# Latent projection from raw transposes, with the rows' norm factor applied afterwards

## The chip, the cores and the metric

The kernel runs on one core of a Trainium2 chip. TensorE multiplies, VectorE and ScalarE do elementwise work, GpSimd (POOL) and SyncE (SP) mostly issue transfers. The metric is the device time of one execution in microseconds (us).

## The reference, cut to what matters

One decoder layer in float32: 512 rows (tokens) of 1024, RMS norm, one wide input projection, two attention branches, a gated merge, and a mixture of 32 experts, four per row. The change touches the first lines alone:

```python
def rmsnorm(x, g):
    y = x * lax.rsqrt(jnp.mean(x * x, axis=-1, keepdims=True) + EPS)
    return y * g

xn = rmsnorm(h, norm_attn_g[l])          # 512 x 1024
proj = xn @ w_in[l]                      # 1024 x 7504
dq, dk, dv, sq, ckv, iq, ik, iw, ga, gb = split_cols(proj)
```

`ckv` is the latent part, 256 columns wide. Each row of `xn` is the row of x times one factor (the inverse root of its mean square), times a gain per column. A factor per row can be applied to the row of a product as well as to the row of its input.

## The kernel before, in words

Every engine has its instructions in an order written out by hand, and waits on semaphores between them. Rows are held in four tiles of 128 (`NT`), the 1024 columns in eight blocks of 128 (`KD`).

At the start SyncE loads x in four tiles (`xbuf`), then the latent weights (`ckv`, 1 MB) and two further blocks of weights, into a ring of three slots. ScalarE squares each tile of x as it lands (L1164) and so gets its mean square. VectorE makes the factors of two tiles at a time (`inv_rms`, fourteen small steps in a chain, L1468 to L1474) and scales both tiles in place (L1484). TensorE waits for each scaled tile (`x_norm`) and turns it, eight transposes a tile, one into each of the eight PSUM banks (L767). When a bank holds all four tiles, ScalarE (even blocks, L1167) or VectorE (odd blocks, L1487) copies it to `xnT`, with the gain of its columns, which lie on partitions now.

From `xnT` TensorE makes the latent groups, one for each tile of rows, eight products of 128x256 in plain float32 each (L758, `G_CKV`). The four groups take banks 0, 1, 0, 1 in turn, and ScalarE copies them out to `cbuf` (L1194). Two small products for the bias rows (`rv0`, `rv1`, L777 and L778, banks 6 and 7) follow; VectorE copies them out (L1506, L1507).

The wide projections are done with split operands: a rounded part (`xe_h` of `xnT` by ScalarE L1170, `early_h` of the weights by ScalarE L1176) and the difference (`xe_l` by VectorE L1490, `early_l` by VectorE L1494), three fast products for each pair (L794). The first L794 writes to banks 4 to 7, so it waits for the copies of `rv0` and `rv1` too. ScalarE's order here is: four squares, four evictions to `xnT`, eight copies to `xe_h`, four leads (`early_lead`, L1176), four evictions of the latent groups, then the squares of the latent rows. VectorE's order: factors and scaling, four evictions, eight differences, four rests (L1494), small terms and a cast (L1501, L1505), the two copies L1506 and L1507, then the norm of the latent rows.

Behind this come 64 pieces of L794 (`early_products`) with the index scores between them, the two attentions, the merge and the router, and from about 790 us the 32 experts, split in the same way (L1077), with all their weights read once from memory.

Of the kernel before, what the change touches and what calls it, by code (L numbers as in the profile page):

```python
# [19 lines left out]
ACT = mybir.ActivationFunctionType  # L20
# [7 lines left out]
P = 128  # L28
D = 1024
S = 512  # L30
NT = S // P
KD = D // P
NH = 8
LAT = 256
# [62 lines left out]
def build(nc, a, out):  # L97
    ctx = ExitStack()
    with ctx:  # L99
# [3 lines left out]
        def sem(name):  # L103
            return ctx.enter_context(nc.semaphore(name))
# [13 lines left out]
        def tiles(ap, n):  # L118
            return ap.rearrange("p (a b) -> p a b", a=n)

        def area(at_kb, kb):
            if at_kb >= 176:
                return nc.alloc_sbuf_tensor_at(f"past{at_kb}", [P, kb * KB], F32, offset=arena_at + at_kb * 1024)[:, :]
            return arena[:, at_kb * KB:(at_kb + kb) * KB]
# [6 lines left out]
        xnT = tiles(area(0, 16), KD)  # L131
# [8 lines left out]
        iqT = tiles(area(64, 16), NH)  # L140
        khT = tiles(area(64, 16), NH)
        xbuf = tiles(area(80, 16), NT)
        vh = tiles(area(80, 16), NT)
        ydT = tiles(area(96, 16), NH)
        ysT = tiles(area(16, 16), NH)
# [50 lines left out]
        cbuf = tiles(work[:, 0:4 * KB], NT)  # L196
# [21 lines left out]
        stat = sb("stat", 64)  # L218
# [71 lines left out]
            sem(n) for n in ("dbst_cast", "dbst_ready", "grep_ready", "gst_cast", "dbraw_in"))  # L290
        wring_in = [sem(f"wring{i}_in") for i in range(NW)]
        act_step, dve_step, pool_step = sem("act_step"), sem("dve_step"), sem("pool_step")
        x_sq, x_norm, c_sq, c_norm = sem("x_sq"), sem("x_norm"), sem("c_sq"), sem("c_norm")
        identb_ready, tok_ready = sem("identb_ready"), sem("tok_ready")
        y_zero = sem("y_zero")
# [46 lines left out]
        def plan(key, b):  # L342
            uses[key] = (b, count[b])
            count[b] += 1
# [13 lines left out]

        for k in range(KD):
            plan(("xT", k), (2 + k) % 8)  # L360
        plan("rv0", 6)
        plan("rv1", 7)
        G_CKV = [("ckv", t) for t in range(NT)]
# [79 lines left out]
        def filled(eng, key):  # L443

            b, n = uses[key]
            eng.wait_ge(full[b], n + 1)
            return bank[b]

        def taken(eng, key):

            b, n = uses[key]
            eng.wait_ge(free[b], n + 1)

        def free_of(key):
            return free[uses[key][0]]
# [151 lines left out]
        def _(pool):  # L607
# [15 lines left out]
            pool.tensor_copy(tok_i[:, :], con[:, C_TOK:C_TOK + NT]).then_inc(tok_ready, 1)  # L623


            pool.wait_ge(mask_row, 3)
            taken(pool, "rv0")
            taken(pool, "rv1")
            pool.dma_start(rv_d, rvec[:, :]).then_inc(rvec_out, 16)
# [96 lines left out]
        def _(pe):  # L726
# [24 lines left out]
            def by_token(keys, chunk, src, cols=512, c0=0, width=512, t0=0):  # L751

                chunk_in(chunk)
                w = chunk_view(chunk, width)
                for t, key in enumerate(keys, t0):
                    o = empty(key)
                    for k in range(KD):
                        ins = pe.matmul(o[:, 0:cols], src[:, k, t * P:(t + 1) * P], w[:, k, c0:c0 + cols], start=(k == 0), stop=(k == KD - 1))  # L758
                    ins.then_inc(full_of(key), 1)
# [1 line left out]

            pe.wait_ge(const_in, 16)
            for t in range(NT):
                pe.wait_ge(x_norm, t + 1)
                for k in range(KD):
                    o = bank[uses["xT", k][0]]
                    ins = pe.transpose(o[:, t * P:(t + 1) * P], xbuf[:, t, k * P:(k + 1) * P], ident)  # L767
                    if t == NT - 1:
                        ins.then_inc(full_of(("xT", k)), 1)

            for k in range(KD):
                taken(pe, ("xT", k))
            by_token(G_CKV, "ckv", xnT, cols=LAT, width=LAT)

            pe.wait_ge(small_in, 16 * 6)
            pe.wait_ge(mask_row, 1)
# [382 lines left out]
        def _(act):  # L1159
# [4 lines left out]
                act.activation(area(16 + 4 * t, 4), xbuf[:, t, :], ACT.Square, accum_out=stat[:, t:t + 1]).then_inc(x_sq, 1)  # L1164
            act.wait_ge(gain_in, 16 * 3)
            for k in range(0, KD, 2):
                act.activation(xnT[:, k, :], filled(act, ("xT", k)), ACT.Copy, scale=gcols[:, k:k + 1]).then_inc(free_of(("xT", k)), 1)  # L1167
            for k in range(KD):
                taken(act, ("xT", k))
                act.activation(xe_h[:, k, :], xnT[:, k, :], ACT.Copy).then_inc(xeh_ready, 1)  # L1170
            def early_lead(p):
                act.wait_ge(wring_in[CH.index(EARLY[p // KD]) % NW], chunk_count(EARLY[p // KD]))
# [17 lines left out]

            for p in range(ERING):
                early_lead(p)
            for key in G_CKV:
                act.activation(cbuf[:, key[1], :], filled(act, key)[:, 0:LAT], ACT.Copy).then_inc(free_of(key), 1)  # L1194
            act.wait_ge(lam_dot, 2)
            act.activation(lam[:, 0:2], lam[:, 0:2], ACT.Exp).then_inc(lam_exp, 1)
            for t in range(NT):
                taken(act, G_CKV[t])
                act.activation(area(48 + t, 1), cbuf[:, t, :], ACT.Square, accum_out=stat[:, 8 + t:9 + t]).then_inc(c_sq, 1)
            act.wait_ge(mask_row, 3)  # L1200
            act.dma_start(y_d[ZROW:ZROW + 1, :], zeros[0:1, 0:D]).then_inc(y_out, 16)
            act.wait_ge(zero_out, 16)

# [251 lines left out]
        def _(dve):  # L1455
# [21 lines left out]
            dve.memset(tabx[NB:NB + 1, :], MASK).then_inc(mask_row, 1)  # L1477
            dve.memset(carrier[:, :], 0.0).then_inc(mask_row, 1)
            dve.memset(zeros, 0.0).then_inc(mask_row, 1)
            for t0 in range(0, NT, 2):  # L1480
                dve.wait_ge(x_sq, t0 + 2)
                inv_rms(stat[:, t0:t0 + 2], 2, D, t0)
                for t in range(t0, t0 + 2):
                    dve.tensor_scalar(xbuf[:, t, :], xbuf[:, t, :], s_rs[:, t:t + 1], None, ALU.mult).then_inc(x_norm, 1)  # L1484
            dve.wait_ge(gain_in, 16 * 3)
            for k in range(1, KD, 2):
                dve.tensor_scalar(xnT[:, k, :], filled(dve, ("xT", k)), gcols[:, k:k + 1], None, ALU.mult).then_inc(free_of(("xT", k)), 1)  # L1487
            for k in range(KD):
                dve.wait_ge(xeh_ready, k + 1)
                dve.tensor_tensor(xe_l[:, k, :], xnT[:, k, :], xe_h[:, k, :].bitcast(F32), ALU.subtract).then_inc(xel_ready, 1)  # L1490
# [439 lines left out]
```

## Time and profile before

| | |
|---|---|
| median of 3 runs | 1944.85 us (1944.3 to 1947.39) |
| the profiled execution | 1944.18 us |
| its span, first to last instruction | 1942.2 us |
| mean granted clock of TensorE | 0.98 |
| busy in the span: TensorE, VectorE, ScalarE | 1853.1, 1517.7, 1162.6 us |
| read from memory / written | 492.79 / 34.68 MB |

The span and all rows are of the one profiled execution. Busy time is the time in which an engine had an instruction running. The granted clock is given as a share of full speed, 2.4 GHz; the lower level is 0.50, 1.2 GHz. In a timeline, rows of like instructions are drawn together (x64: 64 records); a plain float32 product of TensorE leaves two records. What stands behind `<-` in brackets is the instruction that ended the idle time.

### The profile page before, as it was taken

The numbers are of one execution on the slowest core, as the hardware profiler recorded it, in microseconds if no ns is written. First come the engines' busy times: TensorE is split into PE (matmuls) and PEld (weight loads), VectorE is DVE, ScalarE is ACT, GpSimd is POOL, SyncE is SP. The second block draws the span as 40 slices with busy tenths as digits, with TensorE's granted clock in tenths as the row PEclk, the third lists the DMA queues.
The fourth block names the chain that finished last, engine by engine and source line by source line (L and its number), as shares of the span: only waits on it lengthen the run. The fifth ranks groups of instructions, "written<-read, shape, count | busy, mean of one in ns | idle before, by whom it ended". The sixth has DMA issues, their size and how long they took to land.

```text
span 1942.2 us, 25365 instructions
## 1 busy us (share of the span) xinstructions
PE 1853.1 (95%) x8376; PEld 1443.6 (74%) x8380; DVE 1517.7 (78%) x2042; ACT 1162.6 (60%) x1243; POOL 162.6 (8%) x181
## 2 busy tenths in 40 slices
PE   6989989999899998999999999999999999999995
PEld 5866574446788886788888888888888888888883
DVE  5233397887643457999999999999999999999996
ACT  4333324444653324677777777777777777777772
POOL 2000000000000013200000010000000100000014
PEclk9989999999999997999999999999999999999998
DMA  7821213002123345999999999999999999999977
GB/s 224 332 87 62 69 59 115 1 5 84 44 89 126 130 139 168 380 410 395 379 385 387 387 385 377 386 394 376 385 390 382 389 376 389 388 378 390 387 266 274
DMA packets 153111, 522.93 MB, mean 269 GB/s; under 512 B 12348, under 2 KB 17628, under 8 KB 151939
## 3 DMA queue, kind: packets, MB, share of 16 engines
q1 hardware_dynamic: 134208, 454.65, 62.1%
q0 software_dynamic: 14096, 50.70, 7.3%
q10 hardware_dynamic: 4754, 16.92, 2.1%
q8 instruction: 29, 0.48, 0.1%
q14 instruction: 24, 0.19, 0.0%
HBM read 492.79 MB, written 34.68 MB: 272 GB/s over the span
## 4 chain that ended last, share of the span: by engine, by line
PE 56%; DVE 1%; POOL 1%; DMA 1%; issue 0%; ACT 0%; DVEq 0%; ACTq 0%; POOLq 0%
PE psum L1077 52%; PE psum L1083 1%; PE psum L1058 1%; PE psum L1065 1%; POOL arena L712 1%; DMA arena<-y_d,slot_a 0%; DVE arena L1880 0%; DVE arena L1904 0%; DVE arena L1886 0%; DMA y_d<-arena 0%; DVE arena L1892 0%; POOL carrier L664 0%; DVE wl L1778 0%; DVEq L99 0%; ACT ptb L1451 0%
## 5 line engine op out<-in xcount | busy, mean ns | idle before, releaser
L1778 DVE TENSOR_TENSOR wl<-arena,wh 128x2048 fp32r<-128x2048 f32 x384 | 867.5, 2286 | 61.6 <-ACT wh L1380 59.9
L1380 ACT ACTIVATE wh<-arena 128x2048 fp32r<-128x2048 f32 x384 | 732.9, 1918 | 207.5 <-PE psum L1077 187.8
L1077 PE MATMUL psum<-wh,xgh 128*128 128x512 f32 x1024 | 334.8, 408 | 1.0 <-DVE wl L1778 1.0
L1077 PE MATMUL psum<-wl,xgh 128*128 128x512 f32 x1024 | 316.9, 391 | 0.0
L1077 PE MATMUL psum<-wh,xgl 128*128 128x512 f32 x1024 | 315.9, 390 | 0.0
L1077 PEld LDWEIGHTS psum<-wl,xgh 128*128 128x128 f32 x1024 | 192.5, 188 | 41.5
L1077 PEld LDWEIGHTS psum<-wh,xgl 128*128 128x128 f32 x1024 | 192.4, 188 | 41.4
L1077 PEld LDWEIGHTS psum<-wh,xgh 128*128 128x128 f32 x1024 | 188.0, 189 | 41.3 <-DVE wl L1778 1.1
L1077 PE MATMUL psum<-wh,hTh 128*128 128x512 f32 x512 | 161.1, 396 | 3.2 <-issue 1.7
L1077 PE MATMUL psum<-wl,hTh 128*128 128x512 f32 x512 | 158.4, 391 | 0.0
L1077 PE MATMUL psum<-wh,hTl 128*128 128x512 f32 x512 | 157.8, 389 | 0.0
L1646 DVE TENSOR_TENSOR piece_l<-arena,piece_h 128x1024 fp32r<-128x1024 f32 x36 | 44.0, 1225 | 102.0 <-ACT piece_h L1312 102.0
L1077 PEld LDWEIGHTS psum<-wh,hTl 128*128 128x128 f32 x512 | 96.1, 188 | 20.8
L1077 PEld LDWEIGHTS psum<-wl,hTh 128*128 128x128 f32 x512 | 96.1, 188 | 20.6
L1077 PEld LDWEIGHTS psum<-wh,hTh 128*128 128x128 f32 x512 | 93.6, 188 | 21.2 <-issue 3.8
L664 POOL TENSOR_TENSOR carrier<-carrier 1x1 f32<-1x1 f32 x37 | 35.9, 971 | 793.9 <-PE psum L1058 761.5
L794 PE MATMUL psum<-xe_h,early_h 128*128 128x512 f32 x192 | 80.6, 420 | 12.7 <-ACT arena L1188 9.5
L1312 ACT ACTIVATE piece_h<-arena 128x1024 fp32r<-128x1024 f32 x36 | 37.9, 1057 | 84.7 <-PE psum L947 79.1
L1553 DVE SCALAR_TENSOR_TENSOR work<-ptb,arena,work 128x256 f32<-128x256 f32 (+2 forms) x45 | 27.8, 619 | 76.5 <-ACT ptb L1242 75.0
L1494 DVE TENSOR_TENSOR early_l<-arena,early_h 128x512 fp32r<-128x512 f32 x64 | 43.5, 688 | 53.0 <-ACT early_h L1176 52.4
L1242 ACT ACTIVATE ptb<-psum 128x256 f32<-128x256 f32 (+2 forms) x48 | 21.9, 490 | 92.7 <-PE psum L827 92.7
L794 PE MATMUL psum<-xe_h,early_l 128*128 128x512 f32 x192 | 76.9, 401 | 0.0
(306 smaller groups left out, 2727.5 us busy)
## 6 DMA issues: line engine op xcount, KB each, us to landing
arena<-in_w_gate_up_dram SPq DMA_DIRECT2D x256, 1024.0 KB, 7.6
arena<-in_w_down_dram SPq DMA_DIRECT2D x128, 1024.0 KB, 7.6
arena<-in_w_in_dram SPq DMA_DIRECT2D x14, 2048.0 KB, 8.0
y_d<-arena ACTq DMA_DIRECT2D x32, 512.0 KB
y_d<-arena POOLq DMA_DIRECT2D x8, 1024.0 KB, 12.7
skew_d<-rv_d POOLq DMA_DIRECT2D x1, 5120.0 KB, 24.2
arena<-skew_d POOLq DMA_DIRECT2D x2, 2048.0 KB, 9.3
arena<-in_w_branch_diff_dram SPq DMA_DIRECT2D x2, 2048.0 KB, 8.3
```

The source lines that it names most:

```text
L664: pool.tensor_tensor(carrier[:, 1:2], carrier[:, 0:1], carrier[:, 0:1], ALU.add).then_inc(carried, 1)
L712: pool.indirect_dma_start(yg[NK * t + k], None, y_d, bass.IndirectOffsetOnAxis(ap=slot_a[:, t, k:k + 1], axis=0)).then_inc(yg_in[NK * t + ...
L794: ins = pe.matmul(o[i], lhs, rhs, start=(k == 0 and w is wh_ and x is xe_h), stop=(k == KD - 1 and w is wl_))
L1058: ins = pe.transpose(bank[7][:, k * P:(k + 1) * P], xg[:, c:c + P], ident)
L1077: ins = pe.matmul(bank[b + q], x[:, k0 + k, :], w[:, k, q * 512:(q + 1) * 512], start=(first and k == 0 and x is xh and w is h), stop=(las ...
L1242: act.activation(PT[m % 2][:, 0:n], filled(act, key)[:, 0:n], ACT.Relu).then_inc(free_of(key), 1)
L1312: act.activation(h, tiles(late_ring[m % 2], KD)[:, PK * q:PK * q + PK, :], ACT.Copy).then_inc(piece_h_ready, 1)
L1380: act.activation(wh[slot_of(i, pos, NSP)], raw[r], ACT.Copy).then_inc(wh_ready, 1)
L1494: dve.tensor_tensor(early_l(p), chunk_view(EARLY[p // KD])[:, p % KD, :], early_h(p).bitcast(F32), ALU.subtract).then_inc(early_l_ready, 1)
L1553: ins = dve.scalar_tensor_tensor(out=topacc[t], in0=r, scalar=w, in1=topacc[t], op0=ALU.mult, op1=ALU.add)
L1646: dve.tensor_tensor(l, tiles(late_ring[m % 2], KD)[:, PK * q:PK * q + PK, :], h.bitcast(F32), ALU.subtract).then_inc(piece_l_ready, 1)
L1778: dve.tensor_tensor(wl[r], raw[r], wh[slot_of(i, pos, NSP)].bitcast(F32), ALU.subtract).then_inc(wl_ready, 1)
```

## The change

The tiles of x are no longer scaled. TensorE turns them as they land, and the evictions, with the gain, go to a new buffer `xgT` (16 KB a partition). The latent groups are made from `xgT`; the row's factor is applied by ScalarE when it copies the latent result out (`scale=` on L1194). For all other users the normalised `xnT` is still needed. Its factors lie along the free axis there, so they are spread over the partitions by TensorE: VectorE multiplies the identity by the factors of each tile (four diagonal matrices, `rs_diag`), TensorE multiplies a matrix of ones by each of the four (a new group `rsb`, bank 6, between latent groups 0 and 1), and VectorE multiplies the eight blocks of `xgT` by that PSUM row into `xnT`. ScalarE's `xe_h` copies wait for these one by one (`xn_ready`).

```diff
--- before.py
+++ after.py
@@ -140,6 +140,9 @@
         iqT = tiles(area(64, 16), NH)
         khT = tiles(area(64, 16), NH)
         xbuf = tiles(area(80, 16), NT)
+        xgT = tiles(area(96, 16), KD)
+        rs_diag = [area(44, 2)[:, i * P:(i + 1) * P] for i in range(NT)]
+        ones_x = area(46, 1)[:, 0:P]
         vh = tiles(area(80, 16), NT)
         ydT = tiles(area(96, 16), NH)
         ysT = tiles(area(16, 16), NH)
@@ -290,6 +293,7 @@
             sem(n) for n in ("dbst_cast", "dbst_ready", "grep_ready", "gst_cast", "dbraw_in"))
         wring_in = [sem(f"wring{i}_in") for i in range(NW)]
         act_step, dve_step, pool_step = sem("act_step"), sem("dve_step"), sem("pool_step")
+        xn_ready = sem("xn_ready")
         x_sq, x_norm, c_sq, c_norm = sem("x_sq"), sem("x_norm"), sem("c_sq"), sem("c_norm")
         identb_ready, tok_ready = sem("identb_ready"), sem("tok_ready")
         y_zero = sem("y_zero")
@@ -358,6 +362,7 @@
 
         for k in range(KD):
             plan(("xT", k), (2 + k) % 8)
+        plan("rsb", 6)
         plan("rv0", 6)
         plan("rv1", 7)
         G_CKV = [("ckv", t) for t in range(NT)]
@@ -623,7 +628,7 @@
             pool.tensor_copy(tok_i[:, :], con[:, C_TOK:C_TOK + NT]).then_inc(tok_ready, 1)
 
 
-            pool.wait_ge(mask_row, 3)
+            pool.wait_ge(mask_row, 4)
             taken(pool, "rv0")
             taken(pool, "rv1")
             pool.dma_start(rv_d, rvec[:, :]).then_inc(rvec_out, 16)
@@ -761,7 +766,7 @@
 
             pe.wait_ge(const_in, 16)
             for t in range(NT):
-                pe.wait_ge(x_norm, t + 1)
+                pe.wait_ge(x_in[t], 16)
                 for k in range(KD):
                     o = bank[uses["xT", k][0]]
                     ins = pe.transpose(o[:, t * P:(t + 1) * P], xbuf[:, t, k * P:(k + 1) * P], ident)
@@ -770,7 +775,14 @@
 
             for k in range(KD):
                 taken(pe, ("xT", k))
-            by_token(G_CKV, "ckv", xnT, cols=LAT, width=LAT)
+            by_token(G_CKV[:1], "ckv", xgT, cols=LAT, width=LAT)
+            pe.wait_ge(mask_row, 4)
+            pe.wait_ge(x_norm, NT)
+            o = empty("rsb")
+            for t in range(NT):
+                ins = pe.matmul(o[:, t * P:(t + 1) * P], ones_x, rs_diag[t], start=True, stop=True)
+            ins.then_inc(full_of("rsb"), 1)
+            by_token(G_CKV[1:], "ckv", xgT, cols=LAT, width=LAT, t0=1)
 
             pe.wait_ge(small_in, 16 * 6)
             pe.wait_ge(mask_row, 1)
@@ -1164,9 +1176,12 @@
                 act.activation(area(16 + 4 * t, 4), xbuf[:, t, :], ACT.Square, accum_out=stat[:, t:t + 1]).then_inc(x_sq, 1)
             act.wait_ge(gain_in, 16 * 3)
             for k in range(0, KD, 2):
-                act.activation(xnT[:, k, :], filled(act, ("xT", k)), ACT.Copy, scale=gcols[:, k:k + 1]).then_inc(free_of(("xT", k)), 1)
+                act.activation(xgT[:, k, :], filled(act, ("xT", k)), ACT.Copy, scale=gcols[:, k:k + 1]).then_inc(free_of(("xT", k)), 1)
             for k in range(KD):
-                taken(act, ("xT", k))
+                if k < KD - 1:
+                    act.wait_ge(xn_ready, k + 1)
+                else:
+                    taken(act, "rsb")
                 act.activation(xe_h[:, k, :], xnT[:, k, :], ACT.Copy).then_inc(xeh_ready, 1)
             def early_lead(p):
                 act.wait_ge(wring_in[CH.index(EARLY[p // KD]) % NW], chunk_count(EARLY[p // KD]))
@@ -1190,14 +1205,15 @@
 
             for p in range(ERING):
                 early_lead(p)
+            act.wait_ge(x_norm, NT)
             for key in G_CKV:
-                act.activation(cbuf[:, key[1], :], filled(act, key)[:, 0:LAT], ACT.Copy).then_inc(free_of(key), 1)
+                act.activation(cbuf[:, key[1], :], filled(act, key)[:, 0:LAT], ACT.Copy, scale=stat[:, 36 + key[1]:37 + key[1]]).then_inc(free_of(key), 1)
             act.wait_ge(lam_dot, 2)
             act.activation(lam[:, 0:2], lam[:, 0:2], ACT.Exp).then_inc(lam_exp, 1)
             for t in range(NT):
                 taken(act, G_CKV[t])
                 act.activation(area(48 + t, 1), cbuf[:, t, :], ACT.Square, accum_out=stat[:, 8 + t:9 + t]).then_inc(c_sq, 1)
-            act.wait_ge(mask_row, 3)
+            act.wait_ge(mask_row, 4)
             act.dma_start(y_d[ZROW:ZROW + 1, :], zeros[0:1, 0:D]).then_inc(y_out, 16)
             act.wait_ge(zero_out, 16)
 
@@ -1477,14 +1493,24 @@
             dve.memset(tabx[NB:NB + 1, :], MASK).then_inc(mask_row, 1)
             dve.memset(carrier[:, :], 0.0).then_inc(mask_row, 1)
             dve.memset(zeros, 0.0).then_inc(mask_row, 1)
-            for t0 in range(0, NT, 2):
-                dve.wait_ge(x_sq, t0 + 2)
-                inv_rms(stat[:, t0:t0 + 2], 2, D, t0)
-                for t in range(t0, t0 + 2):
-                    dve.tensor_scalar(xbuf[:, t, :], xbuf[:, t, :], s_rs[:, t:t + 1], None, ALU.mult).then_inc(x_norm, 1)
+            dve.memset(ones_x, 1.0).then_inc(mask_row, 1)
+            dve.wait_ge(x_sq, 2)
+            inv_rms(stat[:, 0:2], 2, D, 0)
             dve.wait_ge(gain_in, 16 * 3)
             for k in range(1, KD, 2):
-                dve.tensor_scalar(xnT[:, k, :], filled(dve, ("xT", k)), gcols[:, k:k + 1], None, ALU.mult).then_inc(free_of(("xT", k)), 1)
+                dve.tensor_scalar(xgT[:, k, :], filled(dve, ("xT", k)), gcols[:, k:k + 1], None, ALU.mult).then_inc(free_of(("xT", k)), 1)
+            dve.wait_ge(x_sq, NT)
+            inv_rms(stat[:, 2:4], 2, D, 2)
+            dve.wait_ge(const_in, 16)
+            for t in range(NT):
+                dve.tensor_scalar(rs_diag[t], ident, s_rs[:, t:t + 1], None, ALU.mult).then_inc(x_norm, 1)
+            rs_rows = filled(dve, "rsb")
+            for k in range(KD):
+                taken(dve, ("xT", k))
+                ins = dve.tensor_tensor(xnT[:, k, :], xgT[:, k, :], rs_rows, ALU.mult)
+                ins.then_inc(xn_ready if k < KD - 1 else free_of("rsb"), 1)
+            dve.wait_ge(xn_ready, KD - 1)
+            taken(dve, "rsb")
             for k in range(KD):
                 dve.wait_ge(xeh_ready, k + 1)
                 dve.tensor_tensor(xe_l[:, k, :], xnT[:, k, :], xe_h[:, k, :].bitcast(F32), ALU.subtract).then_inc(xel_ready, 1)
```

## Rows read from the trace of the kernel before

**Rows 1.** The page: the chain that ended last, by engine.
```profile
PE 56%; DVE 1%; POOL 1%; DMA 1%; issue 0%; ACT 0%; DVEq 0%; ACTq 0%; POOLq 0%
```

**Rows 2.** Windows: us; busy PE, PEld, DVE, ACT, POOL; granted clock; DMA share; GB/s.
```profile
20.70:24.00 3.30, 3.30 (x9) 2.65 (x10) 3.30 (x6) 3.30 (x7) 0.00 (x0) 0.56 1.04 374
38.60:90.00 51.40, 51.40 (x218) 40.05 (x218) 17.31 (x34) 20.06 (x25) 5.75 (x10) 1.00 0.90 330
800.00:1900.00 1100.00, 1100.00 (x5092) 899.82 (x5091) 1030.62 (x717) 830.94 (x589) 93.28 (x99) 1.00 0.99 381
```

**Rows 3.** Waits of TensorE, 38 to 790 us: total, times, longest.
```profile
PE psum L794 <- ACT arena L1188: 9.5, 3, 3.4
PE psum L1023 <- DVE arena L1738: 4.8, 2, 4.0
```

**Rows 4.** Timeline of TensorE from 0: start, duration, instruction, idle before.
```profile
11.08 3.48 PE L767 MATMUL psum<-con,arena 128*128 128x128 f32 x16 [11.08 <-DVE arena L1484]
16.18 1.97 PE L767 MATMUL psum<-con,arena 128*128 128x128 f32 x16 [1.62 <-DVE arena L1484]
20.70 15.74 PE L758 MATMUL psum<-arena 128*128 128x256 f32 x64 [2.55 <-DVE arena L1487]
36.37 1.03 PE L777 MATMUL psum<-arena 33*16 33x512 f32 x2
38.56 0.47 PE L794 MATMUL psum<-xe_h,early_h 128*128 128x512 f32 x1 [0.95 <-DVE arena L1507]
```

**Rows 5.** Timeline of ScalarE from 0.
```profile
11.40 1.06 ACT L1164 ACTIVATE arena<-arena 128x1024 f32<-128x1024 f32 x1 [1.23 <-DMA arena<-in_x_dram]
17.49 2.42 ACT L1167 ACTIVATE arena<-psum,gcols 128x512 f32<-128x512 f32 x4 [4.94 <-PE psum L767]
19.79 4.27 ACT L1170 ACTIVATE xe_h<-arena 128x512 fp32r<-128x512 f32 x8
25.30 2.19 ACT L1176 ACTIVATE early_h<-arena 128x512 fp32r<-128x512 f32 x4 [1.24 <-DMA arena<-in_w_in_dram]
27.40 0.36 ACT L1194 ACTIVATE work<-psum 128x256 f32<-128x256 f32 x1
29.57 0.38 ACT L1194 ACTIVATE work<-psum 128x256 f32<-128x256 f32 x1 [1.80 <-PE psum L758]
36.47 0.38 ACT L1194 ACTIVATE work<-psum 128x256 f32<-128x256 f32 x1 [3.07 <-PE psum L758]
```

**Rows 6.** Timeline of VectorE from 0.
```profile
12.58 0.17 DVE L1468 TENSOR_SCALAR stat<-stat 128x2 f32<-128x2 f32 x1 [0.98 <-ACT arena L1164]
15.38 1.42 DVE L1484 TENSOR_SCALAR arena<-arena,stat 128x1024 f32<-128x1024 f32 x2
17.61 2.73 DVE L1487 TENSOR_SCALAR arena<-psum,gcols 128x512 f32<-128x512 f32 x4 [0.82 <-PE psum L767]
20.46 4.91 DVE L1490 TENSOR_TENSOR xe_l<-arena,xe_h 128x512 fp32r<-128x512 f32 x8
25.96 2.50 DVE L1494 TENSOR_TENSOR early_l<-arena,early_h 128x512 fp32r<-128x512 f32 x4 [0.60 <-ACT early_h L1176]
28.91 0.23 DVE L1505 CAST identb<-con 128x128 bf16<-128x128 f32 x1
```

**Rows 7.** Groups by line of VectorE, 600 to 720 us: busy us, mean ns.
```profile
L1672 DVE TENSOR_TENSOR arena<-psum,arena 128x512 f32<-128x512 f32 x4 | 2.5, 682 | 0.0
```

**Rows 8.** Timeline of SyncE at 2.7 us.
```profile
2.73 0.63 SPq L542 DMA_DIRECT2D arena<-in_w_in_dram  x1
```

**Rows 9.** DMA view, issues at 2.7 us: KB each, us to landing.
```profile
arena<-in_w_in_dram SPq DMA_DIRECT2D x1, 1024.0 KB, 13.1
```

**Rows 10.** Windows round a wait of TensorE at 133.5 us.
```profile
133.40:136.50 3.10, 0.14 (x3) 0.06 (x1) 0.97 (x2) 2.90 (x7) 0.00 (x0) 1.00 0.00 0
137.40:140.70 3.30, 3.30 (x10) 2.55 (x8) 0.05 (x1) 0.00 (x0) 0.00 (x0) 0.52 0.00 0
140.70:144.00 3.30, 3.30 (x14) 2.28 (x13) 1.18 (x2) 0.91 (x2) 0.00 (x0) 1.00 0.00 0
```

## What the change does to the time

> **What bounds the kernel now.** First the chain that ended last on the page: what it could follow of the span lies almost wholly on TensorE, 56 of some 60% [rows 1]. That is a sum over stages, so the table by stretches comes next. In the expert stage (800 to 1900 us) TensorE is busy in every microsecond, at a granted clock of 1.00; from 38.6 to 90 us it is busy for 51.40 of 51.40 [rows 2]. Between these two the waits of TensorE are for ScalarE and VectorE, 4.0 us for a router step and the like, and for work that itself waited for TensorE [rows 3]. No transfer with a time of its own ends a wait of TensorE there. So whatever moves the start of the first split product (L794), at 38.56 us, moves the end by as much. The question is one number: where does 38.56 go?
>
> The timeline of the first 40 us says what holds that start today. TensorE does 32 transposes, then at 20.70 the 64 records of the latent projection, then two small products, then L794, after a last wait of 0.95 for VectorE's copy L1507 [rows 4]. The latent groups follow each other with ScalarE's evictions from 29.57 to 36.47, two steps of 3.45 [rows 5]; so the last three groups take 3.45 each and end (at issue) at 36.37, and the first took 20.70 to 36.37 less 3 x 3.45 = 26.02, or 5.32. It is the longer one because the granted clock was 0.56 of full from 20.70 to 24.00, the lower of the two levels, 1.2 GHz, for nearly all of it, after a wait of 2.55 [rows 2, 4]. From the end of the groups to L794 it is 38.56 - 36.37 = 2.19.
>
> **The change part by part.**
>
> *Start of the transposes.* They no longer wait for the factors and the scaling L1484 (two of the four in 1.42, removed from VectorE, [rows 6]), only for the tiles of x. ScalarE's squares wait for the same tiles, and the last of the four starts at 11.40 [rows 5]. Eight transposes a tile take 8 x 3.48/16 = 1.74 by the first sixteen, or 8 x 1.97/16 = 0.99 by the second [rows 4]. So the last tile is turned at 12.4 to 13.2. ScalarE is free at 12.55 and its four evictions take 2.42 [rows 5]: 15.0. VectorE's four take 2.73 [rows 6], from about 12: 14.8.
>
> *Start of the latent projection.* Its weights are issued at 2.73 and land 13.1 later, at 15.83 [rows 8, 9]. That is now the later of the two: start 15.9 instead of 20.70, 4.8 earlier. If nothing else changed this would be the gain.
>
> *First group.* 5.3, as it took before, to 21.2. The ends are 3.45 (full clock throughout) and 6.90 (half throughout). I take 5.3, since again the group begins after a gap, now 2.7 to 3.5.
>
> *Factors and diagonals.* VectorE, after its evictions, does the second chain of fourteen small steps (12.58 to 15.38, 2.8, [rows 6]): 15.0 to 17.8. The four diagonals are 128x128; the nearest row, the cast of 128x128, is 0.23 [rows 6], so 0.9 at most, to 18.7. The group on TensorE runs to 21.2, so this is hidden, by 2.5; with a first group of 3.45 still by 0.6. The added memset of ones is beside the loading of x.
>
> *Broadcast product.* Four of 128 columns in plain float32. A latent product of 256 columns is two records (64 for 32), so four here are eight records of 128 columns, at 0.123 to 0.218 by the transposes: 1.0 to 1.7. I take 1.0, and 0.2 until VectorE has it (two records of 512 columns at the latent records' pace, 3.45/16 for 256, would take 0.86, and the row of L777 says 1.03): 22.4. All of it is on the path.
>
> *Eight scalings of VectorE* (PSUM and SBUF in, 128x512). L1672 has that form, four in 2.5 [rows 7]: eight in 5.0, on the path, to 27.4. ScalarE's rounded copies follow one by one; the last starts at 27.4 and takes 4.27/8 = 0.53 [rows 5].
>
> *The wait that takes the old one's place.* On ScalarE the eviction of latent group 0 stands behind those eight copies and behind four leads (L1176), in order. The leads take 25.30 to 27.40, 2.10, and the eviction 0.36 [rows 5]. So bank 0 comes free at 27.4 + 0.53 + 2.10 + 0.36 = 30.4. Groups 0 and 2 share bank 0. Group 1 follows the broadcast, 22.2 to 25.65, and then TensorE stands 4.75 us for bank 0. Before, the same eviction was out at 27.76, ahead of the end of group 1 (29.5), and cost nothing. The copies of x were then long done, since they needed no broadcast.
>
> *Groups 2 and 3.* From 30.4, 6.90 at full clock. After a wait of 3.0 at 133.5 to 136.5 the clock was 0.52 until 140.7, and then 1.00 again [rows 10]; after the 2.55 ahead of 20.70 likewise. Each fall holds about 3.4 us at half speed, that is a loss of 1.7. A wait of 4.75 should bring one: 30.4 + 6.9 + 1.8 = 39.1. The ends are no fall (37.3) and half speed throughout (44.2).
>
> *The rest.* Small products and copies of their results as before, 2.19: L794 at 41.3. VectorE's own work hides behind this: 27.4 + 4.91 for the eight differences + 3.18 for the four rests, the small terms and the cast (25.96 to 29.14) = 35.5 [rows 6]. The scale operand on ScalarE's eviction costs under 0.1 (four evictions with one take 2.42, eight copies without 4.27, [rows 5]): nothing. What SP issues next (the loads behind the latent group) is asked for 2.7 later, but L794 needs it only after sixteen pieces.
>
> **The sum.** Group 2 began at 20.70 + 5.32 + 3.45 = 29.47; now it begins at 15.9 + 5.3 (group 0) + 1.2 (broadcast) + 5.0 (scalings) + 3.0 (last copy, leads, eviction) = 30.4, 0.9 later. The clock adds 1.8: +2.7. The profiled execution was 1944.18 with a span of 1942.2, so 2.0 lies around the span; the sum on it gives 1946.9. The median of the runs shown is 0.67 above it: 1947.5.
>
> **A rule against the trace.** The first sixteen transposes go at 0.218 each and the second sixteen, in which nothing but transposes ran before, at 0.123 [rows 4]: the array ran at half and then at full speed (the granted clock is printed as 1.00 at both, so here the pace is the witness). The Trainium skill, "TensorE: Matmul & The Clock Gate", Part 4, says that transposes do not count as work that raises the clock. By the trace they do. By the rule the earlier transposes would all be slow and the first latent group too, 6.9 instead of 5.3, which is the first rival below.
>
> **Rivals.**
>
> 1. *The first group wholly at half speed*, because the transposes end at 12.4 to 13.2 and TensorE stands until 15.9: +1.6, and a broadcast at half speed, +0.7 at most; if the second fall is longer too, up to +1. L794 at 42.9 to 44.6, +4.3 to +6.0: 1949 to 1951. For it: two gaps of 2.5 and 3.0 each brought a fall [rows 4, 10]. Against it: the clock from 20.70 to 24.00 was 0.56 and not 0.50 [rows 2], so a group can begin at full clock before the fall.
>
> 2. *The other side: the clock never falls.* The early transposes keep it up over the gap, the first group takes 3.45 (-1.9), the last two 6.9 (-1.8): L794 at 37.6, -1.0: 1943.9. It needs both; with one alone the result is +0.8 to +0.9 (1945.7). Against it: a wait of 4.75 is longer than both that brought a fall.
>
> 3. *The bank wait is not there* (ScalarE ahead of the order that I read). Then VectorE is the bound: 35.5, and 1.16 for its two copies and the way to L794 (37.40 to 38.56, [rows 4]): 36.7, -1.9: 1942.9. Against it: the order of ScalarE's instructions in the program.
>
> 4. *Later falls move.* Before 790 us the granted clock falls several times, as at 137; the stages keep their length only if the same gaps bring the same falls. One more or less is 1.7 either way: 1949.2 or 1945.8.
>
> **Chances.** A measurement of this kernel can tell about 0.2%, 3.9 us, from no change. The forecast with its own range of +1.5 to +3.9 has 0.50. One fall fewer (+0.5 to +1.5) 0.15. Rival 1 0.20, rivals 2 and 3 together 0.08, rival 4 beyond these 0.07. Slower by over 3.9: rival 1 but for its lower edge, and a part of 4, 0.21. Faster by over 3.9: only several moved falls on top of rival 2 or 3, 0.03. The same: 0.76. The range leaves out a tenth on either side: 1943.5 (rival 2's 1943.9 and the like) to 1950.5 (most of rival 1).
>
> **What would show it.** In the timeline after: transposes long before 11; L758 starting at 15.9; broadcast near 21; eight scalings of VectorE of 0.62 each; ScalarE's eviction of group 0 at 30.0, and TensorE waiting over 4 us in L758 for that eviction; granted clock at half just after; L794 at 41.3. Wrong would be a wait of TensorE on VectorE rather than ScalarE ahead of group 2, L794 before 38.5, or L794 as said with an end that does not follow it, for then the stages between have slack that I do not see.

## The result and the profile after

The changed kernel takes 1951.83 us in the median of 7 executions (1948.46 to 1953.31), beside 1945.24 for the kernel before (7 executions, 1941.87 to 1947.39): ratio 1.0028, 95% interval 1.0018 to 1.0038. It is slower. Timed twice more, beside 29 and 25 executions of the kernel before, it gave 1.0036 (1.0022 to 1.0050) and 1.0026 (1.0016 to 1.0037). The forecast was 1947.5, range 1943.5 to 1950.5, and no measurable change as the likeliest outcome. That was wrong: the sum had the right direction, but its 2.7 us stand against 6.6 between the medians and 5.4 by the ratio.

The profiled execution of the changed kernel has a span of 1946.0 against 1942.2, and L794 (now L806) in it starts 2.8 us later. Here is its timeline of TensorE; the columns are start, duration, instruction, and the idle time before with what ended it. It answers to [rows 4].

```profile
5.25 3.68 PE L772 MATMUL psum<-con,arena 128*128 128x128 f32 x16 [5.25 <-DMA con<-in_consts_dram]
9.34 1.25 PE L772 MATMUL psum<-con,arena 128*128 128x128 f32 x8 [0.41 <-DMA arena<-in_x_dram]
11.52 1.09 PE L772 MATMUL psum<-con,arena 128*128 128x128 f32 x8 [0.93 <-DMA arena<-in_x_dram]
16.23 5.38 PE L763 MATMUL psum<-arena 128*128 128x256 f32 x16 [3.61 <-DMA arena<-in_w_in_dram]
21.44 1.05 PE L783 MATMUL psum<-arena 128*128 128x128 f32 x8
22.33 3.62 PE L763 MATMUL psum<-arena 128*128 128x256 f32 x16
30.56 8.66 PE L763 MATMUL psum<-arena 128*128 128x256 f32 x32 [4.61 <-ACT work L1210]
39.15 1.03 PE L789 MATMUL psum<-arena 33*16 33x512 f32 x2
41.35 0.47 PE L806 MATMUL psum<-xe_h,early_h 128*128 128x512 f32 x1 [0.95 <-DVE arena L1533]
```

The whole mechanism can be seen in it. The transposes start at 5.25 and stand for tiles of x alone. The first latent group waits 3.61 for its weights. After group 1 TensorE waits 4.61 for L1210, ScalarE's eviction of group 0, and both waits are followed by a stretch in which the same work takes longer (5.38 for sixteen records, against 3.62). The timelines of VectorE and ScalarE show who is on the path in between; they answer to [rows 5, 6].

```profile
17.52 0.87 DVE L1506 TENSOR_SCALAR arena<-con,stat 128x128 f32<-128x128 f32 x4
22.53 4.87 DVE L1510 TENSOR_TENSOR arena<-arena,psum 128x512 f32<-128x512 f32 x8 [4.14 <-PE psum L783]
```

```profile
23.25 4.81 ACT L1185 ACTIVATE xe_h<-arena 128x512 fp32r<-128x512 f32 x8 [8.30 <-DVE arena L1510]
27.97 2.17 ACT L1191 ACTIVATE early_h<-arena 128x512 fp32r<-128x512 f32 x4
30.05 0.81 ACT L1210 ACTIVATE work<-psum,stat 128x256 f32<-128x256 f32 x2
```

The windows of the same trace (length, busy time of the engines, granted clock, share and rate of the transfers) show the two falls of the clock, to its lower level of 1.2 GHz for most of 16.2 to 20 and of 30.5 to 34, each after a wait.

```profile
16.20:20.00 3.80, 3.77 (x10) 3.06 (x11) 1.95 (x11) 0.00 (x0) 0.00 (x0) 0.55 1.02 232
26.00:30.50 4.50, 0.00 (x0) 0.00 (x0) 4.41 (x8) 4.50 (x10) 0.00 (x0) 0.97 0.74 275
30.50:34.00 3.50, 3.44 (x9) 2.84 (x10) 3.50 (x7) 0.37 (x2) 0.00 (x0) 0.56 0.02 5
34.00:39.00 5.00, 5.00 (x25) 4.26 (x23) 1.41 (x7) 0.47 (x1) 0.00 (x0) 1.00 0.00 0
```

### The profile page after: what moved, and what is told of

Its sections match the earlier page's. It is cut to its first block, busy times and chain, and to the rows that moved or that the text cites. A ratio compares the mean times of both kernels' runs of the same rounds, so it can differ in the third digit from the quotient of the medians.

```text
span 1946.0 us, 25400 instructions
## 1 busy us (share of the span) xinstructions
PE 1855.4 (95%) x8388; PEld 1445.7 (74%) x8388; DVE 1520.0 (78%) x2051; ACT 1163.0 (60%) x1243; POOL 163.1 (8%) x181
## 4 chain that ended last, share of the span: by engine, by line
PE 57%; DVE 1%; DMA 1%; issue 0%; ACT 0%; DVEq 0%; POOL 0%; ACTq 0%; POOLq 0%
PE psum L1089 53%; PE psum L1070 1%; PE psum L1095 1%; PE psum L1077 1%; DMA y_d<-arena 0%; DMA arena<-y_d,slot_b 0%; DVE arena L1912 0%; DVE arena L1930 0%; DVE wl L1804 0%; DVE arena L1918 0%; DVEq L99 0%; ACT ptb L1467 0%; ACT arena L1416 0%; POOL carrier L669 0%; DVE arena L1855 0%
## 5 line engine op out<-in xcount | busy, mean ns | idle before, releaser
L806 PE MATMUL psum<-xe_h,early_h 128*128 128x512 f32 x192 | 81.0, 422 | 12.7 <-ACT arena L1203 9.5
L806 PE MATMUL psum<-xe_h,early_l 128*128 128x512 f32 x192 | 77.3, 402 | 0.0
```

The source lines that it names most:

```text
L806: ins = pe.matmul(o[i], lhs, rhs, start=(k == 0 and w is wh_ and x is xe_h), stop=(k == KD - 1 and w is wl_))
```

## The experiments

Two theories stood after that. Theory A: the change costs the later start of L794 and nothing else; what the median shows beyond that is where the clock falls, which differs from execution to execution. Theory B: there is a second price somewhere behind L794. All ratios below are against the kernel before on the same chip, with 95% intervals.

### The kernel before against itself, and the changed kernel again

> The kernel before, unchanged, timed against itself: what the measurement can tell, and a second trace of it. Ratio 1.000. Theory A (the change costs only the later start of L794, +2.8 us, and what lies beyond it in the median is where the clock of TensorE happens to fall in the later stages): the stretches at the lower clock lie elsewhere than in the first trace, their sum differs by some us, and single executions spread over 5 us. Theory B (the change has a second price of its own of 2 to 4 us behind L794): the pattern of the first trace comes back and the spread is small.

Measured: 1.0001 (0.9991 to 1.0011), 12 executions from 1942.3 to 1948.98; L794 at 37.75 instead of 38.56. Here and below L794 stands for the first split product, whatever its line in the variant.

> The changed kernel again, for a second trace. Both theories: L794 starts at 41.3 to 41.4, 2.8 later than before. Theory A: the median is above that of the kernel before by 2.8 to 5, and the stages from 42 us to the experts differ from the first trace only where the clock fell. Theory B: 5 to 7 us above, with one stage longer by 2 to 4 in both traces.

Measured: 1.0036 (1.0022 to 1.0050), L794 at 43.46, 2.1 later than both theories had it. The timeline of TensorE of this second trace:

```profile
17.02 5.24 PE L763 MATMUL psum<-arena 128*128 128x256 f32 x16 [4.96 <-DMA arena<-in_w_in_dram]
31.21 10.12 PE L763 MATMUL psum<-arena 128*128 128x256 f32 x32 [4.61 <-ACT work L1210]
43.46 0.47 PE L806 MATMUL psum<-xe_h,early_h 128*128 128x512 f32 x1 [0.95 <-DVE arena L1533]
```

and its windows:

```profile
30.50:37.40 6.90, 6.18 (x15) 4.94 (x16) 5.57 (x14) 1.02 (x3) 0.00 (x0) 0.51 0.01 3
37.40:41.00 3.60, 3.60 (x19) 3.12 (x17) 0.00 (x0) 0.47 (x1) 0.00 (x0) 1.00 0.00 0
```

The same 4.61 us of waiting, but the lower clock now holds from 30.5 to 37.4, and groups 2 and 3 take 10.12 instead of 8.66. So the price of that wait isn't one number.

> The changed kernel a third time, for the spread of its start: latent weights landing 13 to 15 after their issue, one fall ahead of group 0 and one ahead of group 2, each of 3.4 or 6.8 us, L794 between 41.3 and 43.5, and 5 to 7 us slower than before.

Measured: 1.0026 (1.0016 to 1.0037), L794 at 42.31. L794 starts at 41.35, 43.46 and 42.31 in the three traces of the changed kernel (mean 42.4) and at 38.56 and 37.75 in the two of the kernel before (38.2): 4.2 us later in the mean, where the forecast had 2.7. The three ratios stand for 5.4, 7.0 and 5.1 us. Their intervals are 3.5 to 7.4, 4.3 to 9.7 and 3.1 to 7.2 us; 4.2 lies in two of them and just under the third.

### A later start of L794 alone

```diff
-            by_token(G_CKV, "ckv", xnT, cols=LAT, width=LAT)
+            by_token(G_CKV[:3], "ckv", xnT, cols=LAT, width=LAT)
+            o, w = empty(G_CKV[3]), chunk_view("ckv", LAT)
+            for k in range(6):
+                pe.matmul(o[:, 0:LAT], xnT[:, k, 3 * P:4 * P], w[:, k, 0:LAT], start=(k == 0), stop=(k == 5))
+            by_token(G_CKV[3:], "ckv", xnT, cols=LAT, width=LAT, t0=3)
```

> The kernel before, with six more products of 128x256 in its last latent group (their result is overwritten by the group itself): TensorE works 6 x 0.43 = 2.6 us longer ahead of L794, without any wait. L794 at 41.1. Theory A: the end moves by 2.6, give or take what moved falls of the clock add, so about 2 to 5 us slower, as the changed kernel. Theory B: 2.6 and no more, since only the changed kernel has the second price.

Measured: 1.0020 (1.0010 to 1.0029), L794 at 40.47 and not at 41.1. In microseconds the ratio is +3.9, from 1.9 to 5.6, for 2.6 put in. The end follows the start, as both theories have it; the interval holds 2.6, so it doesn't tell whether moved falls add anything. The timeline shows something that neither theory had:

```profile
19.95 7.14 PE L758 MATMUL psum<-arena 128*128 128x256 f32 x32 [2.54 <-DVE arena L1491]
28.58 3.72 PE L758 MATMUL psum<-arena 128*128 128x256 f32 x16 [1.49 <-ACT work L1198]
26.07 2.19 ACT L1180 ACTIVATE early_h<-arena 128x512 fp32r<-128x512 f32 x4 [2.76 <-DMA arena<-in_w_in_dram]
28.17 0.63 ACT L1198 ACTIVATE work<-psum 128x256 f32<-128x256 f32 x2
```

Up to group 1 this is the kernel before. The same wait as there, 2.54, brought no fall this time: groups 0 and 1 took 7.14, full speed. But then TensorE waited 1.49 for bank 0, since ScalarE's leads, which stand ahead of the eviction, had themselves waited for their weights until 26.07. So the kernel before has the wait for bank 0 too, behind the slow first group, and it can hide that fall. An estimate: group 2 begins 0.4 after the eviction of group 0 has started (28.17, 28.58). By that the fall costs 1.7 in `before` (eviction at 27.40 [rows 5], group 2 at 29.5), 0.6 in `b_again` (27.60, 28.6) and would have cost 0.1 here. In the changed kernel the scalings, the copies and the eviction all hang on the end of group 0, and a slow first group is paid in full.

### The wait for bank 0 taken away

```diff
-        plan_groups(G_CKV)
+        for key in G_CKV:
+            plan(key, key[1])
```

> The changed kernel with the four latent groups in four banks (0 to 3) instead of two, so that groups 2 and 3 don't wait for ScalarE's eviction of groups 0 and 1; nothing else. If the wait for bank 0 is the price: TensorE's groups end at 32.8 without a pause, the second fall of the clock ahead of 34 us is gone, VectorE becomes the bound with its differences and rests to 35.5, and L794 starts at 36.7, 1.9 earlier than before and 4.6 earlier than in the changed kernel. TensorE then waits 2.9 us ahead of L794, and a fall there would cost up to 1.7. In all 0 to 2 us faster than before. The rival, that ScalarE's order itself is the bound (its evictions last), gives L794 at about 39 to 41.

Measured: 1.0005 (0.9997 to 1.0014). Timeline of TensorE, and its windows after L794 has started:

```profile
16.20 6.56 PE L764 MATMUL psum<-arena 128*128 128x256 f32 x16 [3.86 <-DMA arena<-in_w_in_dram]
23.49 10.53 PE L764 MATMUL psum<-arena 128*128 128x256 f32 x48
37.67 0.47 PE L807 MATMUL psum<-xe_h,early_h 128*128 128x512 f32 x1 [2.48 <-DVE arena L1534]
```

```profile
39.00:42.50 3.50, 3.50 (x10) 2.72 (x9) 3.12 (x15) 0.49 (x1) 1.04 (x1) 0.51 0.20 59
42.50:50.00 7.50, 7.50 (x34) 6.18 (x33) 4.88 (x6) 3.21 (x4) 0.00 (x0) 1.00 1.03 335
```

The three other groups run through, 3.5 each, and L794 starts at 37.67 after a wait for VectorE's copy, 4.7 earlier than in the mean of the changed kernel. So the shared bank was what let ScalarE's order hold up TensorE, and VectorE is next, as the prediction's third rival had it (36.7, with a first group of 5.3; here it took 6.56). But the wait has only moved: 2.48 ahead of L794 brings a fall at 39, which costs 1.7 again. No gain over the kernel before.

### The waits filled, so that the clock stays up

```diff
+            def fill(n):
+                for _ in range(n):
+                    pe.matmul(bank[2][:, 0:LAT], ident, con[:, 0:LAT], start=True, stop=True)
...
-            by_token(G_CKV[1:], "ckv", xgT, cols=LAT, width=LAT, t0=1)
+            by_token(G_CKV[1:2], "ckv", xgT, cols=LAT, width=LAT, t0=1)
+            fill(10)
+            by_token(G_CKV[2:], "ckv", xgT, cols=LAT, width=LAT, t0=2)
```

> The changed kernel with ten products of 128x256 (the identity by itself, into a bank that is free, results unused) between latent groups 1 and 2: TensorE works through 4.3 of the 4.6 us that it waits for bank 0. Theory A (the price beyond the first 2.8 us is the clock: the wait brings a fall of 3.4 or 6.8 us at the lower level, and which of the two differs from execution to execution): no fall after 30 us, groups 2 and 3 take 6.9, L794 at 39.5 to 40 instead of 41.4 to 43.5, 2 to 3.5 us faster than the changed kernel, 2 to 3 slower than before. Theory B (the fall costs nothing, the bank wait and something behind L794 are all): as the changed kernel, 1.0028 to 1.0036 of before.

Measured: 1.0020 (1.0009 to 1.0031); L794 at 41.82, since the first group was a long one (6.69) and the weights landed 13.8 after their issue, but groups 2 and 3 took 7.14, without a fall, where they took 8.66 to 10.12 before. The time alone does not tell this kernel from the changed one.

The next one adds `taken(pe, ("xT", 0))` and `fill(7)` ahead of the first group.

> As the last, and seven such products more while TensorE waits for the latent weights (12.6 to 16.2), after ScalarE has emptied one bank. Theory A: the first fall goes too, the first group takes 3.5 to 4 instead of 5.3 to 6.5, L794 at 37.5 to 38.5, the time as before within 0.1%: with both falls gone the change costs nothing and brings nothing. Theory B: no faster than the last one.

Measured: 1.0007 (0.9999 to 1.0016). Timeline and windows of this one:

```profile
17.93 3.69 PE L763 MATMUL psum<-arena 128*128 128x256 f32 x16 [1.85 <-DMA arena<-in_w_in_dram]
30.95 7.14 PE L763 MATMUL psum<-arena 128*128 128x256 f32 x32 [0.67 <-ACT work L1218]
40.22 0.47 PE L814 MATMUL psum<-xe_h,early_h 128*128 128x512 f32 x1 [0.95 <-DVE arena L1541]
```

```profile
17.90:21.40 3.50, 3.47 (x16) 3.12 (x17) 0.00 (x0) 0.00 (x0) 0.00 (x0) 1.00 1.01 259
31.00:38.00 7.00, 7.00 (x32) 5.93 (x32) 4.43 (x12) 0.64 (x2) 0.00 (x0) 1.00 0.02 7
```

Neither group is slow now, though the weights landed later than in any other trace till then (15.0 after the issue, which is why L794 isn't at 37.5 to 38.5) and group 2 still can't start before 30.9. This kernel does the whole chain of the change, and seventeen products of no use besides; all it lacks is the two falls. From the start of the first group to L794 it takes 22.3 us, where the three traces of the changed kernel take 25.1, 26.4 and 25.5: 3.4 less in the mean. Its time is at 1.0007 where the changed kernel is at 1.0026 to 1.0036, 3.7 to 5.6 us less. So most of the loss is the clock, by the traces and by the times; whether it is more than the 3.4, the intervals leave open.

Is there a second price behind L794, as theory B has it? From the start of L794 to the end of the span it takes 1903.6, 1906.6 and 1908.0 us in `before`, `b_again` and `x_delay`, and 1904.7, 1904.0, 1903.7, 1906.2 and 1909.8 in `after`, `a_again`, `a_third`, `x_load` and `x_bias` (the last two are below): means of 1906.1 and 1905.7. No second price shows, but with this scatter one of 1 or 2 us would not be seen.

### What sets the landing of the latent weights

The prediction took the 13.1 us of one trace. Over the traces it is 12.8 to 15.0.

```diff
             for n, name in enumerate(CH):
+                if n == 1:
+                    sp.wait_ge(wring_in[0], 16)
```

> The changed kernel with one wait more on SyncE: the weights behind the latent ones (2 x 2 MB) are issued only when the latent weights have landed. They then have the transfers to themselves and land at 12 to 13.5 instead of 15.5 to 17.9. Theory A (L794's start is made of the landing, the first group, the broadcast chain and the wait for bank 0, all in a row): L763 starts at 15.1 (evictions), the gap ahead of it is 1 to 2.5 shorter, its fall is less likely, L794 at 39 to 41, 1.5 to 3 us faster than the changed kernel. Theory B (the landing hides behind something): no faster. The third: iq0's weights, now landing at 20 to 21, delay the leads past 28, which they should not.

Measured: 1.0026 (1.0018 to 1.0035). Landing 15.1 after the issue, L763 at 18.04, L794 at 43.61. The expectation had it that the loads behind delay the latent weights. Held back, they leave the transfers at 136 GB/s and 0.59 busy from 16 to 18, and the latent weights are no earlier:

```profile
14.00:16.00 2.00, 0.00 (x0) 0.00 (x0) 1.69 (x11) 0.30 (x1) 0.00 (x0) 0.86 1.02 188
16.00:18.00 2.00, 0.00 (x0) 0.00 (x0) 1.55 (x9) 0.00 (x0) 0.00 (x0) 0.50 0.59 136
```

The other candidate is GpSimd's three bias loads, issued at 11 to 12 us (`pool.wait_ge(wring_in[0], 16)` ahead of them):

> The changed kernel, with GpSimd's three bias loads (256 KB each, issued at 11 to 12 us) held back until the latent weights have landed. Theory A: they share the transfers with the latent weights, which then land 1 to 2 us earlier, at 15 or so (12 to 13 after the issue), and L763 starts at 15.1 to 15.5; L794 at 40.5 to 42, 1 to 2 us less than the changed kernel. Theory B: the latent weights move in 1024 packets of 1 KB, and these are the pace whatever runs beside them: landing 13 to 15 after the issue as before, no change in time.

Measured: 1.0020 (1.0011 to 1.0029); landing 13.3 after the issue, L794 at 42.37. That is within what the traces without the wait show. Nothing moved the landing ahead of 12.8. What sets it stays open; that it is the pace of the 1024 small packets was not tested.

### The way cleared

`v_all` changes what stood in the way: four banks; the small products L789 and L790 ahead of the groups, their copies ahead of the scalings (and their buffer off `xgT`); the broadcast in bank 4; waits for x by the block; VectorE's rests between its differences.

> The changed kernel with what stands in the way of its earlier start moved: latent groups in four banks; the two small products ahead of the latent groups (in the wait for the weights) and their copies ahead of the eight scalings, in a buffer of their own; the broadcast product in another bank; each piece of L794 waiting for its own block of x alone, VectorE's rests between its differences. The path is then TensorE alone: weights at 15.9 to 16.2, group 0 5.3, broadcast 1.0, three groups 10.4, L794 at 32.7 to 33.5, without a wait and a fall ahead of it: 5 us earlier than before, 1940 to 1941. The rival, VectorE still the bound: its first rest is out at 29.3 after the scalings and two differences; if the copies or the leads came later than I read, L794 at 35 to 37 and 1 to 3 us faster than before. A third: earlier transfers of the bias rows delay the weights of iq0 or iq1, and TensorE waits in L794.

Measured: 0.9982 (0.9973 to 0.9991), L794 at 33.42, as expected for TensorE alone. `v_before` is the kernel before, without the change, with the banks and the small products moved in the same way, and VectorE's two copies of their results put behind its differences (that part of the edit is left out here):

```diff
-        plan_groups(G_CKV)
+        for key in G_CKV:
+            plan(key, key[1])
...
-            for k in range(KD):
-                taken(pe, ("xT", k))
-            by_token(G_CKV, "ckv", xnT, cols=LAT, width=LAT)
-
             pe.wait_ge(small_in, 16 * 6)
             pe.wait_ge(mask_row, 1)
             pe.matmul(empty("rv0")[0:2 * NH, :], tabx[:, :], oh33[:, 0:512], start=True, stop=True).then_inc(full_of("rv0"), 1)
             pe.matmul(empty("rv1")[0:2 * NH, 0:RLEN - 512], tabx[:, :], oh33[:, 512:RLEN], start=True, stop=True).then_inc(full_of("rv1"), 1)
+            for k in range(KD):
+                taken(pe, ("xT", k))
+            by_token(G_CKV, "ckv", xnT, cols=LAT, width=LAT)
...
```

> The kernel before, without the change, with the moves of the last one that it can use: four banks for the latent groups, the two small products ahead of them and their copies behind VectorE's differences. TensorE: small products in the wait for the last evictions, groups from about 20.7, 15.7, L794 at 36.4 to 36.6: 1.5 to 2 us faster than before (0.1%), and 3 to 4 slower than the last one, which is what the change is worth once nothing stands in its way.

Measured: 0.9983 (0.9974 to 0.9992), L794 at 33.62, 3 us earlier than expected. The timeline says why:

```profile
18.70 1.02 PE L774 MATMUL psum<-arena 33*16 33x512 f32 x2 [1.32 <-ACT arena L1168]
19.56 0.38 PE L775 MATMUL psum<-arena 33*16 33x128 f32 x2
19.93 14.05 PE L759 MATMUL psum<-arena 128*128 128x256 f32 x64
33.62 0.58 PE L795 MATMUL psum<-xe_h,early_h 128*128 128x512 f32 x1
```

`b_again` is the trace to set beside it, as its groups began at 19.88. Two things went, and together they are the 4.1 us between 37.75 and 33.62. The four groups take 14.05 instead of 15.74, without a fall, and with four banks there is no wait for bank 0 that could take the fall's place. And the 2.2 from the end of the groups to L794 [rows 4], the small products and the wait for VectorE's copies, are off the path. That the two small products kept the clock up is likely, as only 1.32 of the old wait of 2.55 is left, but it isn't shown: `x_delay` had no fall either, with the whole wait. These moves, without any of the change, are worth as much as the change with everything cleared for it.

Filling the wait of the cleared version as well (`fill(4)` ahead of the small products):

> The version with the way cleared, and four products of the identity by itself ahead of the small products, while TensorE waits for the evictions and the bias table's transfers. If the first fall (6.8 us at the lower level in the last trace, first group 5.3) is what keeps L794 at 33.4: first group 3.5 to 4, L794 at 31.5 to 32, 1.5 us faster than that version. The rival: the products come too late (small products wait for transfers until 15) and the fall stays.

Measured: 0.9965 (0.9952 to 0.9978), though in the profiled execution the first group still took 5.38 and L794 was at 33.79, near that of `v_all` and not at 31.5 to 32: the fall stayed, though TensorE now waited 1.86 only. Repeated as

> The same version without that, on the same chip: 0.9965 of before, within 0.9950 to 0.9980; latent groups from 16 to 17.5, L794 at 32 to 34.

with 0.9966 (0.9955 to 0.9977), L794 at 33.58. The traces don't show where the 3 us between these two and `v_all` lie, and the intervals overlap, so that the filling gained them isn't shown. With the latent weights first and a narrower wait for the small products it is

> All of it: the way cleared, latent weights alone on the transfers first, the small products waiting only for the two transfers that they read, three products of the identity in the wait that is left. TensorE: groups from 15.1, first group 3.5 to 4, broadcast at 19, scalings 19.6 to 24.6, groups to 30, L794 at 30 to 31.5, 7 to 8 us before the kernel before: 0.9960 to 0.9970. The rival: VectorE or ScalarE late (leads at 27 to 29, first rest at 27.5), then L794 at 32.

Measured: 0.9976 (0.9966 to 0.9985): the weights landed at 16.7 after their issue, TensorE waited 4.2 for them, L794 at 35.73 and not at 30 to 31.5. The holding back that didn't help in `x_load` doesn't help here either. With the bias loads held back instead:

> The version with the way cleared and the products in the wait (v_warm), with the bias loads held back in the same way. Theory A: latent groups from 15.6 instead of 17.5, L794 at 32 to 33, 1 to 1.5 us faster than v_warm, 0.9950 to 0.9960 of before. Theory B: as v_warm.

Measured: 0.9963 (0.9950 to 0.9976), beside 0.9966 for `v_warm_2`: no difference. Its profiled execution had no fall at all ahead of L794:

```profile
15.81 0.38 PE L787 MATMUL psum<-arena 33*16 33x128 f32 x2
17.00 3.69 PE L765 MATMUL psum<-arena 128*128 128x256 f32 x16 [0.80 <-DMA arena<-in_w_in_dram]
21.41 10.53 PE L765 MATMUL psum<-arena 128*128 128x256 f32 x48
31.59 0.58 PE L814 MATMUL psum<-xe_h,early_h 128*128 128x512 f32 x1
```

`v_warm`, `v_warm_2` and `v_bias` beat both kernels, by some 0.35% of the kernel before. All three have both, the change and the moves, and no run shows how much of the 0.35% the change gives: `v_before`, without it, has 0.17%.

## Why the prediction was wrong

Point by point. *What bounds the kernel*: held; L794's start moves the end (`x_delay`). *Start of the transposes and evictions*: held (5.25; last tile at 12.6; evictions to 15.0). (ScalarE is free at 12.46 by [rows 5], not at 12.55; nothing hangs on it.) *Landing of the weights*: 15.83 was one trace; in the three traces of the changed kernel the first group starts at 16.23, 17.02 and 16.78. This term was 0.3 to 1.1 too small, as nothing waited for that landing before and its spread didn't show. *First group*: 5.38, 5.24, 5.75 for 5.3, and 6.56 and 6.69 in `x_bank` and `x_fill2`, which run the same instructions up to its end. *Factors and diagonals*: hidden, 18.4 for 18.7. *Broadcast, scalings, copies, leads, eviction*: 0.9, 4.87, and group 2 at 30.56 for 30.4. *The wait for bank 0*: 4.61 for 4.75, of ScalarE, as said.

*The step that failed* is how the sum sized the clock: the "5.3, as it took before" of the first group and "the clock adds 1.8" behind the wait for bank 0, each taken from one or two falls of a single trace, with the landing, also of one trace, beside them. The waits, their order and the falls behind them were right; these sizes were not. The runs show, in means over traces:

- The first group starts at 16.6 and takes 5.9 (`after`, `a_again`, `a_third`, `x_bank`, `x_fill2`), for 15.9 and 5.3: 0.7 and 0.6 more.
- Groups 2 and 3, after the same wait of 4.61, take 8.66, 10.12, 8.70, 8.71 and 8.86 (`after`, `a_again`, `a_third`, `x_load`, `x_bias`), and 7.14 when the wait is filled. The fall costs 1.5 to 1.7 in four of five and 3.0 in one. The mean is 9.0, for 8.7: 0.3 more.
- The kernel before starts L794 at 38.2 and not at 38.56: 0.4 more.

That makes 4.7 of the forecast 2.7, beside 5.1 to 7.0 by the ratios. What is left, 0.4 to 2.3 us, isn't found in a place; it is no more than the intervals leave open.

The mean granted clock of all executions says the same from another side: 0.9776, 0.9770 and 0.9776 for the changed kernel, 0.9799 and 0.9797 for the kernel before beside the last two. 0.0021 to 0.0029 of 1946 us is 4.1 to 5.6 us of full clock lost, where 1.8 was forecast. Most of it lies ahead of L794: from 12 us to L794 the granted clock is 0.94 and 0.93 in the two traces of the kernel before and 0.88, 0.78 and 0.83 in the three of the changed kernel, that is 1.7 us of full clock lost in the mean against 5.2. It is an upper end for the time, as a lower clock costs nothing while TensorE stands: in `a_again` the clock was at 0.50 from 13.3 to 17.0, in which TensorE did nothing. `x_fill12` has the same clock as the kernel before, 0.9799, and with it most of the loss is gone.

Rival 1 was the nearest. Its longer second fall came in one trace of five; its first group near half speed came near in `x_bank` and `x_fill2` (6.56 and 6.69, for 6.9). The rule of the Trainium skill ("TensorE: Matmul & The Clock Gate", Part 4) that transposes don't raise the clock is not borne out after either: sixteen at 0.23 each, then eight in 1.25 and eight in 1.09, with nothing else before them. Part 1 of the same page says that the number of slow products at a start differs from run to run of one kernel. That agrees with these traces (5.24 to 6.69 for the same group), and it is what the prediction should have weighed.

*Rival 4*, later falls, is real, but it goes both ways: in the trace of `x_bias` L794 starts 3.8 later than in the first trace of the kernel before, the attention stage at 290 us 9.1 later. How much of it the change causes on average isn't settled; the stretches behind L794, given above, show none.

The error in method: the terms were sized from single falls and a single landing, the range took them as nearly sure, and the forecast of no change stood 1.2 us under the 3.9 that a measurement can tell. A longer first group, a later landing, and that was used up.

## What to carry to other kernels

Where a change takes a wait away, look for what the freed engine meets next in the order of the other engines: here two banks for four groups, whose eviction came early enough only because its engine had nothing ahead of it that waited longer. Waits of TensorE of 2.5 to 6 us cost their own length here and then, after all of those at the start of the kernel but one (`x_delay`), work at half speed. What that costs depends on what stands behind it: 0.1 to 1.7 us in the kernel before, by the estimate above, as a wait for bank 0 took up part of the delay, and 1.5 to 3.0 in the changed one. Small work that stands in the path behind a wait can be moved into it: with two more banks that gained 0.17% here, as much as the change with everything cleared for it. Size a term of the clock by its spread over executions, not by one trace.

## What was not expected of the hardware

The latent weights (1 MB, 1024 packets of 1 KB) took 12.8 to 15.0 us from issue to landing, and 15.1 and 16.7 in the two kernels that held back the 4 MB behind them; taking traffic away never made them earlier. A wait of 2.54 us was followed by a fall of the clock in one execution of the same instructions (`b_again`) and not in another (`x_delay`), and of two waits of nearly one length, 1.86 in `v_warm` and 1.85 in `x_fill12`, the first was followed by one and the second not. Executions of one kernel lie over 8 us (1942 to 1950), and the traces show the falls of the clock in different places: over the 150 us that start 100 us behind L794 the granted clock was 0.98 in the first trace of the kernel before and 0.95 in `x_bias`.
